# Adding the residual rows of the last tiles: GpSimd's adds in SBUF, or accumulating DMAs in DRAM

## The chip, the core and the metric

The kernel runs on one core of a Trainium2 chip. Five engines run programs of their own and meet only through semaphores: TensorE (matmuls and transposes, into PSUM), VectorE, ScalarE, GpSimd, and SyncE, which here only issues DMAs. A DMA moves data between DRAM and SBUF on 16 DMA engines that all queues share. The metric is the device time of one execution in microseconds. The kernel before takes 1151.06 us, the median of 3 runs (1150.44 to 1151.73).

## The reference

One layer of a hybrid decoder, in float32, for a prompt of 1024 tokens behind 16 meta tokens and for 8 single new tokens (the samples). What matters here is how the layer ends:

```python
mix = jnp.concatenate([ret_out, conv_out], axis=-1) @ w_out
h = h + rms_norm(mix, n_mix_post)
xf = rms_norm(h, n_ffn_pre)
gate, up = jnp.split(xf @ w_ffn_in, [D_FF], axis=-1)
h = h + rms_norm((jax.nn.silu(gate) * up) @ w_ffn_out, n_ffn_post)
```

Each output row is a residual row `h`, which is known before the feed-forward network begins, plus a normed row of its result, which is known only at the end. The outputs concerned are `y_prompt` (1024 rows of 1024) and `y_sample` (8 rows of 1024).

## The kernel before

**Stages.** The input projection, the retention and convolution stage and the output projection take the first 390 us or so. The hand-over (about 385 to 470 us) goes over nine tiles of rows, eight of 128 prompt rows and one of the 8 sample rows: it norms the mix, adds the input rows, which gives `h`, and norms and transposes `h` for the feed-forward network. The network then runs in 11 groups of 256 hidden columns and adds its result, transposed, into `ffn_acc` in SBUF. In the last group the down products come in 24 steps, and the output of finished tiles is worked off between them.

**The residual rows.** A tile's `h` lies in one of three buffers of a ring (`h`, "h_ring" in the trace). SyncE writes it to a scratch tensor in DRAM (`h_scr`, L606; semaphores `s_spill`). When the last product has read its operands (L643 on), SyncE loads the last gain `g_last`, and then all nine tiles of `h` back into `h_fin` (L649, `s_tail`).

**The tail of one tile.** The tiles are taken in `LAST_ORDER = (5, 7, 3, 4, 6, 1, 8, 0, 2)`; o is the place in it, so o = 6 is the tile of the 8 samples. For o = 0 to 6:

1. TensorE transposes eight blocks of `ffn_acc` into a pair of PSUM banks (`out_tile`, L2472, instructions on L2488). Tiles o and o + 2 share a pair, so for o = 2 to 6 TensorE first waits until tile o - 2 is scaled (`s_fsc`). Tiles 0 to 6 are transposed after the down steps 9, 12, 15, 17, 19, 21 and 23.
2. ScalarE squares and sums the rows (L1469).
3. VectorE makes the variance (`out_var`, L1989).
4. GpSimd takes it to the power -1/2 (`out_power`, through L682).
5. VectorE multiplies the rows by that and by the gain, from PSUM into `o_last` (`out_scale`, L1997, then `s_fsc`).
6. GpSimd adds `h_fin` (`out_add`, L955, then `s_y`), for o = 6 VectorE does (L2065, `s_yd`).
7. SyncE stores the tile (`store`, L653).

For o = 7 and 8 there is another way: TensorE multiplies `ffn_acc` with a diagonal matrix of the gain (`gain_tile`, L2555), and VectorE scales and adds in one instruction (`out_finish`, L2007), for o = 8 in two halves of 512 columns, each with its own store.

**What sets the order.** Each engine's order is written out by hand. GpSimd: power 0, then for o = 0 to 4 power o + 1 and add o, then powers 6, 7, 8, and add 5. VectorE, behind the last accumulations: variances 6 and 7, scale 6, variance 8, finish 7, the two finishes of 8, add 6. SyncE's stores go in the order 0 to 4, 7, 8 (two), 5, 6, and each waits for its tile, so a store also waits for all before it. SyncE ends with waits for all outputs.

Of the kernel before, what the change touches and what calls it, by code (L numbers as in the profile page):

```python
# [15 lines left out]
ALU = mybir.AluOpType  # L16
ACT = mybir.ActivationFunctionType
AX_X = mybir.AxisListType.X
F32 = mybir.dt.float32
# [3 lines left out]
D = 1024  # L23
SEQ = 1024
META = 16
NS = 8
# [12 lines left out]
T_OUT = SEQ + NS  # L39
TILES = SEQ // P  # L40
# [30 lines left out]
OUT_TILES = [(i * P, P) for i in range(TILES)] + [(SEQ, NS)]  # L71
# [4 lines left out]
LAST_ORDER = (5, 7, 3, 4, 6, 1, 8, 0, 2)  # L76
# [18 lines left out]
def build(nc, x_prompt, x_sample, state_ret, state_conv, meta, n_mix_pre, n_mix_post, n_ffn_pre,  # L95
# [4 lines left out]
    with ctx:  # L100
# [3 lines left out]
        def sem(name):  # L104
            return ctx.enter_context(nc.semaphore(name))
# [30 lines left out]
        o_last = at("o_last", [P, 9, D], A)  # L136
# [16 lines left out]
        h = [at(f"h_ring{i}", [P, D], B + 4096 * i) for i in range(3)]  # L153
# [33 lines left out]
        h_fin = [at(f"h_fin{t}", [P, D], CTAIL + 4096 * t if t < 5 else x0_at + 4096 * (t - 5)) for t in range(9)]  # L187
# [84 lines left out]
        s_tail = sem("h_back_in")  # L272
# [5 lines left out]
            "ffn_products_done", "p1_copied", "u2_done", "u3_done", "gate2_done", "gate2_silu", "up2_done",  # L278
            "act2_done", "gate1_silu", "up1_done", "act1_done"))
        s_ahi, s_alo, s_down, s_acc = (sem(n) for n in ("act_hi_done", "act_lo_done", "down_done", "acc_added"))  # L280
        s_fT, s_fsc, s_y = (sem(n) for n in (
            "ffn_transposed", "ffn_scaled", "y_done"))
        s_yd, s_yout = sem("y_done_vector"), sem("y_out")

        block = ctx.enter_context(nc.Block())

        h_scr = nc.dram_tensor("h_scratch", [T_OUT, D], F32, kind="Internal").ap()
        v_scr = nc.dram_tensor("v_scratch", [NS, RW], F32, kind="Internal").ap()

        def half_of(t):  # L290

# [201 lines left out]
        def _(sp):  # L493
# [109 lines left out]
            for o, t in enumerate(TILE_ORDER):  # L603
                c0, n = OUT_TILES[t]
                sp.wait_ge(s_h, o + 1)
                sp.dma_start(h_scr[c0:c0 + n, :], h[o % 3][0:n, :]).then_inc(s_spill[o % 3], 16)  # L606
                if 1 <= o and o + 2 < 9:
                    sp.wait_ge(s_hs, o)
                    sp.wait_ge(s_spill[(o - 1) % 3], 16 * ((o - 1) // 3 + 1))
                    load_h(o + 2)  # L610
# [33 lines left out]
            for r in range(3):  # L644
                sp.wait_ge(s_spill[r], 3 * 16)
            sp.dma_start(g_last[:, :], n_ffn_post[0:1, :].to_broadcast([P, D])).then_inc(s_gpre, 16)
            for t in LAST_ORDER:
                c0, n = OUT_TILES[t]
                sp.dma_start(h_fin[t][0:n, :], h_scr[c0:c0 + n, :]).then_inc(s_tail, 16)  # L649
            def store(t, cols):  # L650
                c0, n = OUT_TILES[t]
                dst = y_prompt[0, c0:c0 + n, cols] if t < TILES else y_sample[:, 0, cols]
                sp.dma_start(dst, o_last[0:n, t, cols]).then_inc(s_yout, 16)  # L653

            for o in range(5):
                sp.wait_ge(s_y, o + 1)
                store(LAST_ORDER[o], slice(0, D))
            sp.wait_ge(s_yd, 1)
            store(LAST_ORDER[7], slice(0, D))
            for i in range(2):  # L660
                sp.wait_ge(s_yd, 2 + i)
                store(LAST_ORDER[8], slice(i * 512, (i + 1) * 512))
            sp.wait_ge(s_y, 6)
            store(LAST_ORDER[5], slice(0, D))
            sp.wait_ge(s_yd, 4)
            store(LAST_ORDER[6], slice(0, D))

            sp.wait_ge(s_yout, 10 * 16)
            for i in range(H):
                sp.wait_ge(s_state[i], 32)  # L670
            sp.wait_ge(s_cpout, 16)
# [4 lines left out]
        def _(pool):  # L676
# [269 lines left out]
            def out_power(o):  # L946
                n, q = OUT_TILES[LAST_ORDER[o]][1], 96 + 3 * o
                power(st[0:n, q + 2:q + 3], st[0:n, q + 1:q + 2], s_var, 9 + o + 1, s_rstd)

            def out_add(o):  # L950
                t = LAST_ORDER[o]
                n = OUT_TILES[t][1]
                pool.wait_ge(s_tail, 9 * 16)
                pool.wait_ge(s_fsc, o + 1)
                g.tensor_tensor(o_last[0:n, t, :], o_last[0:n, t, :], h_fin[t][0:n, :], ALU.add).then_inc(s_y, 1)  # L955

            pool.wait_ge(s_gpre, 32)
            g.tensor_tensor(g_diag[:, :, :], g_last[:, :].rearrange("p (k n) -> p k n", k=KT),
                            ident.unsqueeze(1).to_broadcast([P, KT, P]), ALU.mult).then_inc(s_nh, 1)
            out_power(0)  # L960
            for o in range(5):
                out_power(o + 1)
                out_add(o)
            out_power(6)
            out_power(7)
            out_power(8)
            out_add(5)


        @block.scalar  # L970
# [503 lines left out]
        def _(dve):  # L1474
# [526 lines left out]
            def out_finish(o, cols, count):  # L2001
                t = LAST_ORDER[o]
                n, q = OUT_TILES[t][1], 96 + 3 * o
                dve.wait_ge(s_tail, 9 * 16)
                dve.wait_ge(s_rstd, 9 + o + 1)
                dve.wait_ge(s_xT, 9 + count)
                v.scalar_tensor_tensor(out=o_last[0:n, t, cols], in0=ps2[0:n, GAIN_PAIRS[o], cols],  # L2007
                                       scalar=st[0:n, q + 2:q + 3], in1=h_fin[t][0:n, cols],
                                       op0=ALU.mult, op1=ALU.add).then_inc(s_yd, 1)
# [50 lines left out]
            out_finish(7, slice(0, D), 1)  # L2060
            out_finish(8, slice(0, 512), 2)
            out_finish(8, slice(512, D), 2)
            t = LAST_ORDER[6]
            dve.wait_ge(s_fsc, 7)
            v.tensor_tensor(o_last[0:NS, t, :], o_last[0:NS, t, :], h_fin[t][0:NS, :], ALU.add).then_inc(s_yd, 1)  # L2065


        @block.tensor
# [547 lines left out]
```

## Time and profile before

| | us |
|---|---|
| median of 3 runs | 1151.06 |
| lowest, highest | 1150.44, 1151.73 |
| the profiled execution: its own time | 1149.94 |
| its span in the profile | 1148.1 |
| TensorE busy in the span | 1131.3 (99%) |
| VectorE, GpSimd, ScalarE busy | 793.5, 606.9, 442.4 |

The span runs from the first to the last instruction that the profiler saw, and the execution's own time is that plus what lies around it. Times in the rows below are microseconds from the start of the span. PE is TensorE's matmuls, PEld its weight loads, DVE VectorE, ACT ScalarE, POOL GpSimd, SP SyncE; a q behind an engine's name is its sequencer or DMA queue, where the duration of a DMA row is that of issuing it and not of the transfer. L955 is line 955 of the kernel. "Idle before" is the time in which the engine stood still ahead of an instruction, with what ended it.

### The profile page before, as it was taken

To read this page: it belongs to the slowest core of one execution; us is meant where nothing else is said; L and a number is where in the kernel's file an instruction comes from. 1 tells how busy PE (TensorE), PEld (TensorE's weight loads), DVE (VectorE), ACT (ScalarE), POOL (GpSimd) and SP (SyncE) were. 2 spreads that over 40 slices of the span, in tenths; PEclk is the share of its full clock that TensorE was granted. 3 is DMA by queue.
4 is the path that set the end of the run, shared out by engine and by line. 5 is a ranking of instruction groups with operands and counts; after the bars stand their busy time and mean duration, and the time that the engine had idled before them with its cause. 6 is when DMAs were issued, how large, how long until landed. Compare 5 with 4: busy or idle time off the path is not lost.

```text
span 1148.1 us, 22756 instructions
## 1 busy us (share of the span) xinstructions
PE 1131.3 (99%) x8585; PEld 1111.3 (97%) x8585; DVE 793.5 (69%) x1218; ACT 442.4 (39%) x814; POOL 606.9 (53%) x458
## 2 busy tenths in 40 slices
PE   8999999999999999999999999999999999999997
PEld 7999999999999888999999999999999999999997
DVE  6459899963566357776776767685959495958646
ACT  6444444333346455433333242424233333333323
POOL 2066788404123564574746556565657574737416
PEclk9999999999999999999999999999999999999999
DMA  9311111103153531221211111121111212121144
GB/s 297 123 37 56 37 55 38 55 1 104 38 138 102 167 113 71 75 73 42 71 37 55 55 55 55 37 73 37 52 58 37 73 37 73 37 73 37 55 151 164
DMA packets 102359, 84.51 MB, mean 74 GB/s; under 512 B 2722, under 2 KB 89378, under 8 KB 102298
## 3 DMA queue, kind: packets, MB, share of 16 engines
q1 hardware_dynamic: 102258, 83.68, 23.5%
q8 instruction: 36, 0.59, 0.2%
q14 instruction: 17, 0.14, 0.0%
q10 hardware_dynamic: 48, 0.10, 0.0%
HBM read 72.86 MB, written 11.38 MB: 73 GB/s over the span
## 4 chain that ended last, share of the span: by engine, by line
PE 89%; POOL 3%; DVE 3%; issue 2%; DMA 1%; ACT 1%; DVEq 0%; SPq 0%; POOLq 0%; ACTq 0%
PE ps L462 28%; PE ps L464 28%; PE ps L463 28%; DVE w_ring L1828 1%; POOL o_last L955 1%; POOL st L682 1%; PE ps L2182 1%; PE ps L2310 1%; PE ps L2254 1%; PE ps L2311 1%; DMA x_st<-in_x_prompt 1%; PE ps L2201 1%; PE ps L2385 1%; POOL h_ring L873 0%; DVE xn_lo L1504 0%
## 5 line engine op out<-in xcount | busy, mean ns | idle before, releaser
L2025 DVE TENSOR_TENSOR ffn_acc<-ps,ffn_acc 128x516 f32<-128x516 f32 x264 | 183.8, 696 | 8.3 <-PE ps L464 2.5
L462 PE MATMUL ps<-xn_hi,w_hi 128*128 128x350 f32 (+2 forms) x576 | 187.2, 325 | 0.9 <-DVE xn_lo L1504 0.9
L464 PE MATMUL ps<-xn_lo,w_hi 128*128 128x350 f32 (+2 forms) x576 | 185.2, 322 | 0.0
L463 PE MATMUL ps<-xn_hi,w_lo 128*128 128x350 f32 (+2 forms) x576 | 184.9, 321 | 0.0
L462 PE MATMUL ps<-x_hi,w_ring 128*128 128x260 f32 x604 | 170.8, 283 | 1.0 <-DVE e_s L1862 0.8
L464 PE MATMUL ps<-x_lo,w_ring 128*128 128x260 f32 x604 | 170.5, 282 | 0.0
L463 PE MATMUL ps<-x_hi,w_ring 128*128 128x260 f32 x604 | 170.4, 282 | 0.0
L463 PE MATMUL ps<-x_both,w_ring 128*128 128x256 f32 x604 | 170.0, 281 | 0.0
L464 PE MATMUL ps<-x_both,w_ring 128*128 128x256 f32 x604 | 169.7, 281 | 0.0
L462 PE MATMUL ps<-x_both,w_ring 128*128 128x256 f32 x604 | 168.4, 279 | 0.0
L462 PE MATMUL ps<-act_hi,w_ring 128*128 128x258 f32 x560 | 158.1, 282 | 0.4 <-DVE e_s L1877 0.4
L463 PE MATMUL ps<-act_hi,w_ring 128*128 128x258 f32 x560 | 158.0, 282 | 0.0
L464 PE MATMUL ps<-act_lo,w_ring 128*128 128x258 f32 x560 | 157.9, 282 | 0.0
L1828 DVE TENSOR_TENSOR w_ring<-f_raw,w_ring 128x512 fp32r<-128x512 f32 x137 | 105.3, 787 | 57.7 <-ACT w_ring L1305 56.9
L1305 ACT CAST w_ring<-f_raw 128x512 fp32r<-128x512 f32 x157 | 95.0, 619 | 116.8 <-POOL f_raw L826 83.1
L682 POOL TENSOR_TENSOR st<-st,nhalf 128x1 f32<-128x1 f32 (+4 forms) x54 | 37.1, 687 | 181.6 <-DVE st L1722 59.8
L462 PEld LDWEIGHTS ps<-x_hi,w_ring 128*128 128x128 f32 x604 | 113.9, 189 | 2.4 <-DVE w_ring L1828 1.1
L462 PEld LDWEIGHTS ps<-x_both,w_ring 128*128 128x128 f32 x604 | 114.1, 189 | 0.0
L464 PEld LDWEIGHTS ps<-x_both,w_ring 128*128 128x128 f32 x604 | 113.8, 188 | 0.0
L464 PEld LDWEIGHTS ps<-x_lo,w_ring 128*128 128x128 f32 x604 | 113.6, 188 | 0.0
L463 PEld LDWEIGHTS ps<-x_hi,w_ring 128*128 128x128 f32 x604 | 113.5, 188 | 0.0
L463 PEld LDWEIGHTS ps<-x_both,w_ring 128*128 128x128 f32 x604 | 113.2, 187 | 0.0
(281 smaller groups left out, 2737.9 us busy)
## 6 DMA issues: line engine op xcount, KB each, us to landing
f_raw<-in_w_ffn_in SPq DMA_DIRECT2D x44, 512.0 KB, 3.9
raw<-in_w_in SPq DMA_DIRECT2D x24, 512.0 KB, 3.7
f_raw<-in_w_ffn_out SPq DMA_DIRECT2D x22, 512.0 KB, 4.3
x_st<-in_x_prompt SPq DMA_DIRECT2D x8, 512.0 KB, 7.8
h_ring<-in_x_prompt SPq DMA_DIRECT2D x8, 512.0 KB, 3.5
h_scratch<-h_ring SPq DMA_DIRECT2D x8, 512.0 KB, 3.7
h_fin<-h_scratch SPq DMA_DIRECT2D x8, 512.0 KB
out<-o_last SPq DMA_DIRECT2D x7, 512.0 KB
```

Source lines behind the costliest of these rows:

```text
L462: nc.tensor.matmul(out, hi, mhi, start=first, stop=False, skip_group_check=resumes)
L463: nc.tensor.matmul(out, lo, mhi, start=False, stop=False, skip_group_check=resumes)
L464: return nc.tensor.matmul(out, hi, mlo, start=False, stop=last, skip_group_check=resumes)
L682: g.tensor_tensor(dst, src, nhalf[0:src.shape[0], 0:src.shape[1]], ALU.pow).then_inc(done, 1)
L955: g.tensor_tensor(o_last[0:n, t, :], o_last[0:n, t, :], h_fin[t][0:n, :], ALU.add).then_inc(s_y, 1)
L1305: s.copy(w_slot(k, 0, first), w_op(k, first)).then_inc(s_ohi, 1)
L1828: v.tensor_tensor(w_slot(k, 1, first), w_op(k, first), w_slot(k, 0, first).bitcast(F32), ALU.subtract).then_inc(s_olo, 1)
L2025: v.tensor_tensor(a, tile_banks(i), a, ALU.add).then_inc(s_acc, 1)
L2182: ins = mm(ps[:, 4, hh * DH:(hh + 1) * DH], ins_k[0:rows, hh, :], ins_v[0:rows, hh, :], start=True, stop=True)
L2201: ins = mm(ps[:, 2, hh * P:(hh + 1) * P], kT[:, hh, c], qT[:, hh, c], start=True, stop=True)
L2254: ins = mm(ps[0:H * NS, 5, P:2 * P], q_spread[:, j, :], state_sb[:, hh, b, :], start=j == 0, stop=j == H * NS - 1, skip_group_check=True)
L2310: mm(out, ST[:, n % 2, hh, :], vT[:, hh, c], start=True, stop=False)
```

## The change

`h_scr` is gone: SyncE writes a tile's residual rows straight into their place in the output (`y_rows`). In the tail SyncE reloads only the two tiles of o = 7 and 8. For o = 0 to 6 the scaled tile in `o_last` holds no residual; GpSimd issues a DMA with `accum_op=ALU.add`, which adds it to the rows in DRAM. GpSimd first waits, once, for the spills. VectorE's add for the samples and SyncE's stores of tiles 0 to 6 are gone. Accumulates 5 and 6 now stand between powers 6 and 7, and 7 and 8. SyncE's last waits are for three stores and seven accumulates.

```diff
@@ hand-over, SyncE
-                sp.dma_start(h_scr[c0:c0 + n, :], h[o % 3][0:n, :]).then_inc(s_spill[o % 3], 16)
+                sp.dma_start(y_rows(t), h[o % 3][0:n, :]).then_inc(s_spill[o % 3], 16)
@@ tail, SyncE
-            for t in LAST_ORDER:
-                c0, n = OUT_TILES[t]
-                sp.dma_start(h_fin[t][0:n, :], h_scr[c0:c0 + n, :]).then_inc(s_tail, 16)
-            def store(t, cols):
-                c0, n = OUT_TILES[t]
-                dst = y_prompt[0, c0:c0 + n, cols] if t < TILES else y_sample[:, 0, cols]
-                sp.dma_start(dst, o_last[0:n, t, cols]).then_inc(s_yout, 16)
-
-            for o in range(5):
-                sp.wait_ge(s_y, o + 1)
-                store(LAST_ORDER[o], slice(0, D))
+            for t in LAST_ORDER[7:]:
+                sp.dma_start(h_fin[t][:, :], y_rows(t)).then_inc(s_tail, 16)
+
             sp.wait_ge(s_yd, 1)
-            store(LAST_ORDER[7], slice(0, D))
+            sp.dma_start(y_rows(LAST_ORDER[7]), o_last[:, LAST_ORDER[7], :]).then_inc(s_yout, 16)
             for i in range(2):
+                cols = slice(i * 512, (i + 1) * 512)
                 sp.wait_ge(s_yd, 2 + i)
-                store(LAST_ORDER[8], slice(i * 512, (i + 1) * 512))
-            sp.wait_ge(s_y, 6)
-            store(LAST_ORDER[5], slice(0, D))
-            sp.wait_ge(s_yd, 4)
-            store(LAST_ORDER[6], slice(0, D))
-
-            sp.wait_ge(s_yout, 10 * 16)
+                sp.dma_start(y_rows(LAST_ORDER[8], cols), o_last[:, LAST_ORDER[8], cols]).then_inc(s_yout, 16)
+
+            sp.wait_ge(s_yout, 3 * 16)
+            sp.wait_ge(s_yadd, 7 * 16)
@@ tail, GpSimd
             def out_add(o):
+
                 t = LAST_ORDER[o]
-                n = OUT_TILES[t][1]
-                pool.wait_ge(s_tail, 9 * 16)
                 pool.wait_ge(s_fsc, o + 1)
-                g.tensor_tensor(o_last[0:n, t, :], o_last[0:n, t, :], h_fin[t][0:n, :], ALU.add).then_inc(s_y, 1)
-
+                pool.dma_start(y_rows(t), o_last[0:OUT_TILES[t][1], t, :], accum_op=ALU.add).then_inc(s_yadd, 16)
+
+            for r in range(3):
+                pool.wait_ge(s_spill[r], 48)
@@
             out_power(6)
+            out_add(5)
             out_power(7)
+            out_add(6)
             out_power(8)
-            out_add(5)
@@ tail, VectorE
-                dve.wait_ge(s_tail, 9 * 16)
+                dve.wait_ge(s_tail, 2 * 16)
@@
-            t = LAST_ORDER[6]
-            dve.wait_ge(s_fsc, 7)
-            v.tensor_tensor(o_last[0:NS, t, :], o_last[0:NS, t, :], h_fin[t][0:NS, :], ALU.add).then_inc(s_yd, 1)
```

with the function of both:

```python
def y_rows(t, cols=slice(0, D)):
    c0, n = OUT_TILES[t]
    return y_prompt[0, c0:c0 + n, cols] if t < TILES else y_sample[:, 0, cols]
```

## Rows read from the trace of the kernel before

**Rows 1.** The page: engine busy times, and the granted clock in 40 slices
```profile
PE 1131.3 (99%) x8585; PEld 1111.3 (97%) x8585; DVE 793.5 (69%) x1218; ACT 442.4 (39%) x814; POOL 606.9 (53%) x458
...
PEclk9999999999999999999999999999999999999999
```

**Rows 2.** Chain of waits, 1117 to 1149: shares by line, last piece (start, us, what)
```profile
by line: POOL o_last L955 31.9%; issue 19.7%; POOL st L682 12.0%; DVE o_last L2065 4.5%; DVE o_last L2007 3.8%; DVEq L100 3.8%; DVE o_last L1997 2.9%; PE ps L2488 2.4%; DVE ffn_acc L2039 1.8%; PE ps L464 1.2%; PE ps L462 1.1%; PE ps L463 1.
...
1143.33 1.45 DVE o_last L2065
```

**Rows 3.** Timeline of GpSimd: start us, us, instruction, [idle before, and what ended it]
```profile
1119.57 0.55 POOL L682 TENSOR_TENSOR st<-st,nhalf 128x1 f32<-128x1 f32 x1 [6.95 <-DVE st L1989]
...
1127.36 0.55 POOL L682 TENSOR_TENSOR st<-st,nhalf 128x1 f32<-128x1 f32 x1 [0.83 <-DVE st L1989]
1127.88 2.40 POOL L955 TENSOR_TENSOR o_last<-o_last,h_fin 128x1024 f32<-128x1024 f32 x1
1130.23 0.56 POOL L682 TENSOR_TENSOR st<-st,nhalf 128x1 f32<-128x1 f32 x1
...
1138.79 1.06 POOL L682 TENSOR_TENSOR st<-st,nhalf 8x1 f32<-8x1 f32 x2
```

**Rows 4.** Timeline of VectorE, 1129 to 1145
```profile
1129.55 0.14 DVE L1989 TENSOR_SCALAR st<-st 128x1 f32<-128x1 f32 x1
...
1130.89 1.28 DVE L1997 SCALAR_TENSOR_TENSOR o_last<-ps,st,g_last 128x1024 f32<-128x1024 f32 x1 [0.84 <-POOL st L682]
...
1136.61 1.28 DVE L1997 SCALAR_TENSOR_TENSOR o_last<-ps,st,g_last 128x1024 f32<-128x1024 f32 x1 [0.84 <-POOL st L682]
...
1139.43 1.27 DVE L1997 SCALAR_TENSOR_TENSOR o_last<-ps,st,g_last 8x1024 f32<-8x1024 f32 x1 [0.72 <-POOL st L682]
...
1140.69 2.64 DVE L2007 SCALAR_TENSOR_TENSOR o_last<-ps,st,h_fin 128x1024 f32<-128x1024 f32 x3
1143.24 1.54 DVE L2065 TENSOR_TENSOR o_last<-o_last,h_fin 8x1024 f32<-8x1024 f32 x1
```

**Rows 5.** Timeline of TensorE's matmuls, 1132 to 1142
```profile
1132.32 0.85 PE L2488 MATMUL ps<-t_sm,ffn_acc 128*128 128x128 f32 x6 [0.41 <-DVE o_last L1997]
...
1135.14 1.03 PE L2488 MATMUL ps<-t_sm,y_smp 128*8 128x128 f32 x8 [0.34 <-issue]
...
1138.04 1.07 PE L2488 MATMUL ps<-t_sm,ffn_acc 128*128 128x128 f32 x8
...
1138.94 2.84 PE L2555 MATMUL ps<-g_diag,ffn_acc 128*128 128x128 f32 x24
```

**Rows 6.** Timeline of SyncE's issues: three of the stretches with stores
```profile
1126.56 6.95 SPq L653 DMA_DIRECT2D out<-o_last  x3
...
1141.98 1.05 SPq L653 DMA_DIRECT2D out<-o_last  x2
...
1143.36 1.75 SPq L653 DMA_DIRECT2D out<-o_last  x3
```

**Rows 7.** The line of the stores: count, duration of an issue in ns (min/median/max)
```profile
L653 SPq DMA_DIRECT2D out<-o_last x10: 298/332/568, 1126.6 to 1144.8; - x10
```

**Rows 8.** Stretches at the end: engines' busy us, granted clock, DMA share, GB/s
```profile
1142.80:1143.00 0.20, 0.00 (x0) 0.00 (x0) 0.20 (x1) 0.00 (x0) 0.20 (x1) 1.00 1.07 430
...
1146.80:1147.00 0.20, 0.00 (x0) 0.00 (x0) 0.00 (x0) 0.00 (x0) 0.00 (x0) 0.50 1.05 144
```

**Rows 9.** The closing instructions: SyncE leaves its last wait
```profile
L100 SPq COMPARE_BRANCH  x1: 38/38/38, 1147.8 to 1147.8; - x1
```

**Rows 10.** The scratch tensor: its nine spills
```profile
DMA to landing us min/median/max: 2.6/3.7/5.0
```

**Rows 11.** Stretches during the reloads (columns as in rows 8)
```profile
1114.00:1116.00 2.00, 2.00 (x13) 2.00 (x12) 1.00 (x3) 0.00 (x0) 0.00 (x0) 1.00 1.03 420
```

**Rows 12.** Stretch in which the first store's data move
```profile
1127.40:1128.40 1.00, 1.00 (x12) 1.00 (x10) 0.74 (x2) 0.20 (x1) 1.00 (x2) 1.00 0.97 393
```

**Rows 13.** The line that loads the hand-over's input rows (L583): issue to landing
```profile
DMA to landing us min/median/max: 3.2/3.5/5.9
```

More of the change, by code:

```diff
@@ L280, in build @@
         s_ahi, s_alo, s_down, s_acc = (sem(n) for n in ("act_hi_done", "act_lo_done", "down_done", "acc_added"))
-        s_fT, s_fsc, s_y = (sem(n) for n in (
-            "ffn_transposed", "ffn_scaled", "y_done"))
-        s_yd, s_yout = sem("y_done_vector"), sem("y_out")
+        s_fT, s_fsc = sem("ffn_transposed"), sem("ffn_scaled")
+        s_yd, s_yout = sem("y_done"), sem("y_out")
+        s_yadd = sem("y_added_in_dram")
         block = ctx.enter_context(nc.Block())
-        h_scr = nc.dram_tensor("h_scratch", [T_OUT, D], F32, kind="Internal").ap()
         v_scr = nc.dram_tensor("v_scratch", [NS, RW], F32, kind="Internal").ap()
+        def y_rows(t, cols=slice(0, D)):
+            c0, n = OUT_TILES[t]
+            return y_prompt[0, c0:c0 + n, cols] if t < TILES else y_sample[:, 0, cols]
         def half_of(t):
```

## The prediction

> **What bounds the kernel now.** The page's first part comes first: TensorE is busy 99% of the span, and the granted clock is full in every slice [rows 1]. The change adds or removes no matmul, so it can act only where TensorE does not set the end. The chain of waits, cut to the last 31 us, shows where that is: GpSimd's adds of the residual (L955) carry 31.9% of it and its rsqrt steps (L682) 12.0%, with VectorE's add for the sample rows (L2065) as the last piece [rows 2].
>
> Tiles are numbered here by their place in the last order, so 6 is the samples and 7 and 8 are the fused ones. GpSimd's timeline shows how they queue: from 1127.36 to 1139.85 it never rests, a power of 0.55 and an add of 2.4 in turn [rows 3]. From tile 3 on, each power waits behind the add before it. The variance of tile 3 is ready at 1129.69 (VectorE, 1129.55 + 0.14), its power starts at 1130.23, and VectorE sits idle 0.84 before the scale [rows 3, 4]. TensorE then waits 0.41 for that scale, since the next transposes reuse its bank [rows 5]. The same gap of 0.84 to 0.86 stands before the scales of tiles 4 and 5 [rows 4].
>
> The end itself is DMA. VectorE's fused finishes end at 1143.33, its sample add at 1144.78 [rows 4]. SyncE issues two stores from 1141.98 and three from 1143.36 [rows 6]. Their data flow from 1142.8 without a gap until about 1146.95 [rows 8]: 1.57 MB (512 KB for tile 7, twice 256 KB for 8, 512 KB for 5, 32 KB for the samples) in 4.1 us. SyncE leaves its waits at 1147.8, which is 0.85 after the last data [rows 8, 9]. The span closes at 1148.1. The profiled execution's own time is 1149.94, so 1.84 lies around the span; it is 1.1 below the median of 1151.06. I work out a difference and apply it to the median.
>
> **The hand-over (about 390 to 464 us).** The nine spills go to the output in place of a scratch tensor: same queue, sizes and waits, and they land in 2.6 to 5.0 us in this trace [rows 10]. Cost 0. GpSimd's new waits for the spills were satisfied 650 us earlier: 0.
>
> **The reloads.** SyncE reads back two tiles, not nine: 3.2 MB less in 1107 to 1120. TensorE was busy 2.00 of 2.00 us in such a stretch [rows 11], and GpSimd's idle time before the first power was for VectorE (6.95) [rows 3]. Nothing waits for those bytes, so 0, both ways.
>
> **GpSimd, middle of the tail.** An add of 2.39 becomes one DMA issue of unknown length d; no GpSimd DMA is in this trace. Bounds: SyncE's issue of the same 512 KB is 0.30 to 0.57 [rows 7], so 0.3 below; the add it replaces, 2.4, above. It is 128 small items for the reading and for the writing side, and GpSimd's smallest instruction on 128 partitions is 0.55 [rows 3]; I take twice that, 1.1. With d up to about 1.7 GpSimd is free when each variance is ready. Walking forward, with the row's 0.08 from variance to power, 0.55, 0.1, and 1.28 for the scale:
> - tile 3: power 1129.77, not 1130.23, scale ends 1131.7 (0.46 early); TensorE's wait of 0.41 goes.
> - tile 4: variance 0.46 early, and its add wait of 0.5 goes too: scale ends 1134.13 (0.9 early).
> - tile 5: scale ends 1136.56, not 1137.89 (1.33 early).
> - TensorE is then limited by its own work: sample transposes at 1134.45, not 1135.14, last transposes at 1137.1, not 1138.04 [rows 5]. Its last 24 matmuls (2.84) end at 1140.85, not 1141.78.
> - ScalarE's squares follow (0.7 early for 6 and 7, 0.94 for 8).
>
> **GpSimd, end of the tail.** Now two issues stand in front of powers 7 and 8. Power 6 ends 1137.4, DMA(5) follows, power 7 ends at 1137.95 + d. VectorE must first do variance 7, the 1.27 us scale of the samples (to 1139.3) and variance 8, so finish 7 starts at 1139.4 and hides the issue while d is under 1.45. DMA(6) waits for the samples' scale: power 8 ends at 1140.0 + d, and finish 8 could start at 1140.9. With d = 1.1 that is 0.2 late: finishes 8 end at 1142.65, not 1143.33. VectorE's sample add of 1.54, which stood after them, goes.
>
> **The last bytes.** A store's data start 0.82 after its issue (1141.98 to 1142.8; 1126.56 to about 1127.4) [rows 6, 8, 12]. Stores 7, 8a, 8b are issued at 1140.65, 1141.95 and 1142.65. On idle DMA engines their data end at 1144.1, SyncE leaves 0.85 later, 1145.0: 2.8 less than 1147.8. But now the accumulates share the engines.
>
> An accumulate of 512 KB, a microseconds of engine time, is not in this trace either. Lower bound: it costs what a store does, 1.33 (512 KB at 393 GB/s) [rows 12]. Upper: a load and a store one after the other with all their latency, 3.5 + 3.7 = 7.2 (median landings) [rows 10, 13]. It must read the rows in DRAM besides what a store does, and the reloads ran at 420 GB/s, 1.25 for 512 KB [rows 11]. With transfers queued, bandwidths count more than latencies, so 1.25 + 1.33 = 2.6. Six tiles: data of the first at 1125.7 to 1128.3; of the second from 1129.45, and from there the engines have no rest (issues come every 2.4 to 3 us): 1129.45 + 5 x 2.6 = 1142.45. At 1141.5, when store 7 could begin, 0.95 is left, and 2.67 of stores: 1145.1, and 0.85: 1146.0. That is **1.8 less** than 1147.8, so 1151.06 - 1.8 = **1149.3**.
>
> [...]
>
> **Rivals.**
> - *B, the issue is as long as the add (d near 2.4).* [...] Against: it touches no 128x1024 data. The middle gains nothing; power 6 ends 1139.3, DMA(5) 1141.7, power 7 1142.25, DMA(6) 1144.65, power 8 1145.2, finishes 8 at 1146.75, landing 2.35 later, 1149.1: 1.3 slower, 1152.4. At d = 1.9, with the middle's gain still there, the same walk ends at 1146.15, so the two meet 1147.8 at about d = 2.2.
> - *C, the DMA engines fall behind: slower.* Place: the 16 engines from 1129 on. The end is 1129.45 + 5a + 2.67 + 0.85, against 1147.8: from a = 2.96 on the change loses, and from 3.42 (153 GB/s of result) it loses over 2.3 us. For a above 3.75 the first tile joins: a = 3.9 gives 1125.7 + 23.4 + 3.5 = 1152.6, that is 1155.9; a = 7.2 would give some 1176. For it: landings of 3.5 and 3.7 show that latency outweighs bytes, and read-add-write has both in series. Against: stores and loads in the trace run with engines full.
> - *D, the accumulate is nearly free (a under 2.2) and d is short.* Then the end is VectorE's finishes: 2.8 less, with d = 0.9 or below 3.0: 1148.1 to 1148.3. Against it: an extra read of every byte.
> - *The change does not do what it says*: an accumulate could be started late behind a busy ring, which shows as C.
>
> **How the numbers follow.** My case (a 2.2 to 3.1, d to 1.7) holds 0.50 and gives 1148.3 to 1151.7. B 0.14, C from 3.1 up 0.30, D 0.06. A measurement tells about 0.2%, 2.3 us, from no change. Under 1148.76 needs a below 2.5: 0.26 from my case and all of D, 0.32. Slower by over 2.3 us: 0.28 of C and 0.04 of B with a backlog as well, 0.32. The rest, 0.36, is within. The range of 8 in 10 goes from 1148.1 (D) to 1156 (C at a = 3.9); my case alone is 1148.3 to 1151.7.
>
> **What would show it.** GpSimd's queue shows seven DMA issues: their length is d, and above 1.5 the finishes move late. The scales of tiles 3 to 5 should lose their 0.84 idle time, TensorE its 0.41. A stretch table of 1129 to 1142 should show the DMA engines' share near 1; if it is below half, D holds, if SyncE waits last for an accumulate and the share is full past 1146, C. The prediction is wrong if the granted clock or the body before 1106 us moves, or if the first GpSimd DMA costs over 3.2 us: it can start at 1124.17, and power 2 starts at 1127.36.

## The result: slower by 0.27%

| | before | changed |
|---|---|---|
| median, us (10 runs each, same chip) | 1151.02 | 1153.68 |
| lowest to highest | 1149.53 to 1151.73 | 1151.11 to 1155.07 |
| ratio of the changed kernel to the one before | | 1.0027 [1.0019, 1.0034] |
| the profiled execution: its own time, span | 1149.94, 1148.1 | 1152.93, 1151.1 |

The change costs 3.1 us by the ratio, 2.2 to 3.9 by the interval (the two medians are 2.7 apart). The forecast was 1.8 faster. The time lies inside the forecast's range, but the direction is wrong. The slower side was expected from one of the rivals: the DMA engines falling behind.

**The profile after.** The page first: its head, the engines, one DMA queue and one group of DMA issues (count, KB each, median us from issue to landing).

```profile
span 1151.1 us, 22739 instructions
...
PE 1132.1 (98%) x8585; PEld 1111.8 (97%) x8585; DVE 792.2 (69%) x1217; ACT 442.1 (38%) x814; POOL 599.2 (52%) x459
...
q0 software_dynamic: 896, 3.18, 1.6%
...
out<-o_last POOLq DMA_DIRECT2D x6, 512.0 KB, 5.7
```

TensorE is busy for 0.8 us more than in [rows 1] and the span is 3.0 longer, so the difference is idle time of TensorE or lies behind its last matmul. Queue q0 is GpSimd's own and is new: 3.18 MB of accumulates. Its six full tiles land 5.7 us after their issue.

GpSimd's timeline shows where the time goes. Against [rows 3] an issue stands where an add stood.

```profile
1119.09 0.55 POOL L676 TENSOR_TENSOR st<-st,nhalf 128x1 f32<-128x1 f32 x1 [6.66 <-DVE st L1985]
...
1123.65 1.14 POOL L948 DMA_DIRECT2D out<-o_last  x1
...
1127.42 0.90 POOL L948 DMA_DIRECT2D out<-o_last  x1
...
1129.86 0.87 POOL L948 DMA_DIRECT2D out<-o_last  x1
1131.77 0.56 POOL L676 TENSOR_TENSOR st<-st,nhalf 128x1 f32<-128x1 f32 x1 [1.04 <-DVE st L1985]
1135.60 0.92 POOL L948 DMA_DIRECT2D out<-o_last  x1 [3.27 <-issue]
1136.21 0.90 POOL L676 TENSOR_TENSOR st<-st,nhalf 128x1 f32<-128x1 f32 x1
1136.74 1.24 POOL L948 DMA_DIRECT2D out<-o_last  x1
```

Up to power 4 all is early and smooth: each issue takes about 0.9 us (the first 1.14), and GpSimd rests one to two microseconds before each power. Then accumulate 3 stands 3.27 us before it issues. "issue" means that nothing the profile records released it. Tile 3 itself was long scaled. Power 5 is queued behind it, and so is the rest of the tail.

VectorE's timeline shows what that does to tile 5 and the finishes (compare [rows 4]):

```profile
1130.00 1.28 DVE L1993 SCALAR_TENSOR_TENSOR o_last<-ps,st,g_last 128x1024 f32<-128x1024 f32 x1 [0.43 <-POOL st L676]
...
1137.21 1.28 DVE L1993 SCALAR_TENSOR_TENSOR o_last<-ps,st,g_last 128x1024 f32<-128x1024 f32 x1 [2.77 <-POOL st L676]
...
1142.37 1.28 DVE L2003 SCALAR_TENSOR_TENSOR o_last<-ps,st,h_fin 128x1024 f32<-128x1024 f32 x1 [0.46 <-PE ps L2548]
1144.15 1.41 DVE L2003 SCALAR_TENSOR_TENSOR o_last<-ps,st,h_fin 128x512 f32<-128x512 f32 x2 [0.50 <-PE ps L2548]
```

The scale of tile 3 has 0.43 of idle time before it, not 0.84. But the scale of tile 5 comes at 1137.21, after 2.77 idle, where it came at 1136.61. The finishes end at 1144.15 + 1.41 = 1145.56, not 1143.33.

TensorE's timeline (compare the last two of [rows 5]):

```profile
1138.64 1.94 PE L2481 MATMUL ps<-t_sm,ffn_acc 128*128 128x128 f32 x8 [2.02 <-DVE o_last L1993]
1140.37 3.65 PE L2548 MATMUL ps<-g_diag,ffn_acc 128*128 128x128 f32 x24
```

It waits 2.02 us for the scale of tile 5. After that the same eight transposes take 1.94 instead of 1.07, and the same 24 matmuls 3.65 instead of 2.84.

The table by stretches (columns as in [rows 8, 11]: engines' busy us, granted clock, DMA share, GB/s) explains both that and the end:

```profile
1133.00:1134.00 1.00, 1.00 (x10) 0.89 (x10) 1.00 (x3) 0.65 (x2) 0.00 (x0) 1.00 1.07 213
...
1135.00:1136.00 1.00, 1.00 (x11) 1.00 (x10) 0.00 (x0) 0.99 (x2) 0.41 (x1) 1.00 0.00 0
1136.00:1137.00 1.00, 0.62 (x6) 0.43 (x4) 0.00 (x0) 0.91 (x1) 1.00 (x3) 1.00 0.00 0
...
1139.00:1140.00 1.00, 1.00 (x7) 1.00 (x6) 0.70 (x1) 0.00 (x0) 0.98 (x3) 0.50 1.07 213
...
1147.00:1148.00 1.00, 0.00 (x0) 0.00 (x0) 0.00 (x0) 0.00 (x0) 0.00 (x0) 1.00 1.02 383
1148.00:1149.00 1.00, 0.00 (x0) 0.00 (x0) 0.00 (x0) 0.00 (x0) 0.00 (x0) 0.94 0.45 176
1149.00:1150.00 1.00, 0.00 (x0) 0.00 (x0) 0.00 (x0) 0.00 (x0) 0.00 (x0) 0.50 0.14 55
```

From 1135 to 1137 the DMA engines move nothing, in the middle of a stage that has more for them than they can do in time. TensorE's granted clock is 0.50 at 1139; the engine had been idle from 1136.62 to 1138.64 before it. And at the very end the DMA share, which is a mean over the 16 engines, is 0.45 and then 0.14, the busy time of some 7 and then 2 of them: the last stores run out thinly. The closing instruction of [rows 9] comes 2.9 later:

```profile
L100 SPq COMPARE_BRANCH  x1: 38/38/38, 1150.7 to 1150.7; - x1
```

### The profile page after: what moved, and what is told of

It is laid out like the page before. It is cut to its first block, busy times and chain, and to the rows that moved or that the text cites. A ratio compares the mean times of both kernels' runs of the same rounds, so it can differ in the third digit from the quotient of the medians.

```text
span 1151.1 us, 22739 instructions
## 1 busy us (share of the span) xinstructions
PE 1132.1 (98%) x8585; PEld 1111.8 (97%) x8585; DVE 792.2 (69%) x1217; ACT 442.1 (38%) x814; POOL 599.2 (52%) x459
## 3 DMA queue, kind: packets, MB, share of 16 engines
q0 software_dynamic: 896, 3.18, 1.6%
## 4 chain that ended last, share of the span: by engine, by line
PE 84%; DVE 5%; POOL 5%; DMA 2%; issue 2%; ACT 1%; DVEq 0%; POOLq 0%; SPq 0%; ACTq 0%
PE ps L466 26%; PE ps L468 26%; PE ps L467 26%; DMA f_raw<-in_w_ffn_in 2%; DVE w_ring L1824 2%; PE ps L2175 1%; POOL f_sum L811 1%; POOL st L676 1%; POOL f_sum L809 1%; PE ps L2303 1%; PE ps L2247 1%; DVE ffn_acc L2021 1%; PE ps L2304 1%; PE ps L2194 1%; POOL f_raw L812 1%
## 5 line engine op out<-in xcount | busy, mean ns | idle before, releaser
L466 PEld LDWEIGHTS ps<-x_both,w_ring 128*128 128x128 f32 x604 | 114.1, 189 | 0.1
L468 PEld LDWEIGHTS ps<-x_both,w_ring 128*128 128x128 f32 x604 | 113.8, 188 | 0.0
L1522 DVE SCALAR_TENSOR_TENSOR ps<-u,cw,ps 128x1024 f32<-128x1024 f32 x87 | 111.9, 1286 | 1.9
```

The source lines that it names most:

```text
L466: nc.tensor.matmul(out, hi, mhi, start=first, stop=False, skip_group_check=resumes)
L468: return nc.tensor.matmul(out, hi, mlo, start=False, stop=last, skip_group_check=resumes)
L1522: v.scalar_tensor_tensor(out=win if w == 0 else tap_acc, in0=win, scalar=cw[:, ct, w:w + 1], in1=tap_acc, op0=ALU.mult, op1=ALU.add).then_ ...
```

## The theory, and the runs

Theory: accumulate 3 cannot be issued until earlier ones have made room. The kernel gives GpSimd's DMAs a scratch area of 1024 B (`dynamic_dma_scratch_size`), the ring of the expectations below, and all seven accumulates count on one semaphore, so "an earlier one is done" may have to mean "all issued so far are done". What lies in the area (I call it descriptors in the expectations) no run shows; they can only show how many DMAs it has room for. The times fit: accumulate 2 is issued at 1129.86, a landing takes 5.7, and 1129.86 + 5.7 = 1135.56, against the 1135.60 at which accumulate 3 goes. Rivals: the accumulate's engine time alone (rival C of the prediction), TensorE's clock, or the hand-over.

Each experiment was timed in 5 rounds beside the kernel before; e1 to e4 shared a chip, e5 to e8 another, e9 to e11 a third. The body of the kernel ends at slightly different times in single executions (power 0 starts between 1119.1 and 1122.0). To compare profiles I therefore use the **tail**: from the start of power 0 to SyncE's leaving its last wait. Before it is 1147.8 - 1119.57 = 28.2 us [rows 3, 9].

| run | ratio to before [95%] | x 1151, us | power 0 | SyncE leaves | tail, profiled | tail - 28.2 |
|---|---|---|---|---|---|---|
| the change | 1.0027 [1.0019, 1.0034] | +3.1 | 1119.09 | 1150.7 | 31.6 | +3.4 |
| e1_own_sems | 0.9999 [0.9990, 1.0008] | -0.1 | 1120.65 | 1148.0 | 27.35 | -0.9 |
| e2_ring_1344 | 1.0042 [1.0029, 1.0055] | +4.8 | 1121.72 | 1151.8 | 30.1 | +1.9 |
| e3_own_sems_ring | 1.0001 [0.9992, 1.0010] | +0.1 | 1120.43 | 1148.0 | 27.6 | -0.6 |
| e4_four | 0.9992 [0.9983, 1.0001] | -0.9 | 1121.73 | 1148.5 | 26.8 | -1.4 |
| e5_plain | 0.9974 [0.9963, 0.9986] | -3.0 | 1121.53 | 1146.5 | 25.0 | -3.2 |
| e6_three | 0.9983 [0.9974, 0.9992] | -2.0 | 1122.03 | 1149.0 | 27.0 | -1.2 |
| e7_spill_only | 0.9998 [0.9989, 1.0007] | -0.2 | 1120.05 | 1148.2 | 28.15 | 0.0 |
| e8_keep_clock | 1.0025 [1.0015, 1.0036] | +2.9 | 1119.53 | 1150.6 | 31.1 | +2.9 |
| e9_samples_by_vector | 1.0002 [0.9993, 1.0011] | +0.2 | 1120.02 | 1146.9 | 26.9 | -1.3 |
| e10_three_and_half | 0.9984 [0.9975, 0.9993] | -1.8 | 1121.01 | 1147.6 | 26.6 | -1.6 |
| e11_three_again | 0.9992 [0.9983, 1.0002] | -0.9 | 1119.10 | 1146.0 | 26.9 | -1.3 |

Most tails agree with the timing to 1 us, which is about what the intervals allow. e2 (1.9 against 4.8) and e9 (-1.3 against +0.2) agree less well; a single execution has no interval of its own.

### e1_own_sems: a semaphore for each accumulate

```diff
-        s_yadd = sem("y_added_in_dram")
+        s_yadd = [sem(f"y_added_in_dram{o}") for o in range(6)]
...
-                pool.dma_start(..., accum_op=ALU.add).then_inc(s_yadd, 16)
+                pool.dma_start(..., accum_op=ALU.add).then_inc(s_yadd[o % 6], 16)
```

Four small semaphores of the first stage are merged with others here.

> All seven accumulates as in the change, but accumulates 0 to 5 signal a semaphore each (6 shares that of 0). In the changed kernel accumulate 3 stood 3.27 us before it was issued, until the data of all three before it had landed. Theory S (the wait for room counts on the shared semaphore, so it is for the youngest of the accumulates): accumulate 3 now waits for accumulate 0 alone, which lands at about 1130, so it is issued at once at 1132.4; TensorE's wait of 2.0 us and the fall of its clock go; 2 to 3 us faster than the change, 1150.5 to 1151.7. Rival R (the wait is for the whole ring to drain): the 3.3 us stay and the time is that of the change, 1153.7. Rival A (accumulates are simply slow, the DMA engines set the end): the stall goes but the end moves by under 1 us.

Measured: 0.9999. GpSimd's timeline around accumulate 3, and below it the line of all seven issues (shortest, median, longest issue in ns):

```profile
1133.32 0.56 POOL L676 TENSOR_TENSOR st<-st,nhalf 128x1 f32<-128x1 f32 x1 [1.04 <-DVE st L1985]
1133.84 0.89 POOL L948 DMA_DIRECT2D out<-o_last  x1
1135.75 0.57 POOL L676 TENSOR_TENSOR st<-st,nhalf 128x1 f32<-128x1 f32 x1 [1.02 <-DVE st L1985]
```

```profile
L948 POOL DMA_DIRECT2D out<-o_last x7: 626/874/1135, 1125.2 to 1140.4; - x7
```

The wait is gone, with the same scratch area. The finishes end 22.75 us after power 0; in the kernel before it was 1143.33 - 1119.57 = 23.76. So the gain of the middle is real, 1.0 us, and the wait cost (1.0027 - 0.9999) x 1151 = 3.2 us. The two ratios come from different chips, and each has an interval of about 1 us; the profiled tails differ by 31.6 - 27.35 = 4.3. What is left is no gain in the timing, and 0.9 us in the profiled tail.

### e2_ring_1344: more room, one semaphore

```diff
-    nc = _bacc.Bacc(..., dynamic_dma_scratch_size=1024)
+    nc = _bacc.Bacc(..., dynamic_dma_scratch_size=1344)
```

> The change with the scratch for GpSimd's DMA descriptors raised from 1024 to 1344 bytes, one shared semaphore as in the change. [...] Theory S: accumulate 3 is issued without a wait, and the stall moves to accumulate 4, which waits for accumulate 3's landing: about 1139 instead of 1135, power 6 behind it late by some 3 us; the time about that of the change, 1152.5 to 1155. Theory that the ring has nothing to do with it: accumulate 3 still waits 3.3 us at the same place.

Before the run it was only my estimate that 1344 B holds four accumulates and not five.

Measured: 1.0042, GpSimd's timeline:

```profile
1134.92 0.86 POOL L948 DMA_DIRECT2D out<-o_last  x1
1136.83 0.57 POOL L676 TENSOR_TENSOR st<-st,nhalf 128x1 f32<-128x1 f32 x1 [1.05 <-DVE st L1985]
1141.02 0.90 POOL L948 DMA_DIRECT2D out<-o_last  x1 [3.62 <-issue]
```

Accumulate 3 (at 1134.92) goes at once, and now accumulate 4 waits, 3.62 us, until about the landing of the youngest one (1134.92 + 5.7 = 1140.6). This shows that it is room: three accumulates fit in 1024 B and a fourth doesn't, four fit in 1344 B and a fifth doesn't. If room is all that counts, one takes over 1344/5 = 269 B and at most 1344/4 = 336 B, by my estimate. Together with e1 it shows the second half: with one semaphore the wait is for the youngest accumulate, with own ones for the oldest at most, which in e1 had landed some 3.0 us before accumulate 3 was issued (1125.21 + 5.6 = 1130.8, against 1133.84). More room only moved the wait to where it hurts more: powers 6, 7 and 8 stand behind it.

### e3_own_sems_ring: both

```diff
-        s_yadd = sem("y_added_in_dram")
+        s_yadd = [sem(f"y_added_in_dram{o}") for o in range(6)]
...
-    nc = _bacc.Bacc(..., dynamic_dma_scratch_size=1024)
+    nc = _bacc.Bacc(..., dynamic_dma_scratch_size=1344)
```

> Both: own semaphores and 1344 bytes. Theory S: no stall anywhere, the same tail as with own semaphores alone or 0 to 1 us better (accumulates 4 and 5 no longer wait for 1 and 2, which land near 1134 and 1137): 1150 to 1151.5. What is left above my prediction of 1149.3 is then the accumulates' time on the DMA engines (3.0 to 3.1 us each by the queue's share in the changed kernel, against the 2.6 that I took).

Measured: 1.0001, like e1. With own semaphores the room is not felt.

### e4_four: only tiles 1 to 4 accumulate

```diff
+        ADDED = (1, 2, 3, 4)
...
+                if o in ADDED:
+                    pool.dma_start(y_rows(t), o_last[...], accum_op=ALU.add).then_inc(s_yadd, 16)
+                else:
+                    pool.wait_ge(s_tail, 5 * 16)
+                    g.tensor_tensor(o_last[:, t, :], o_last[:, t, :], h_fin[t][:, :], ALU.add).then_inc(s_y, 1)
```

Tiles 0, 5 and 6 are reloaded, added and stored as in the kernel before; 1344 B, one semaphore. The experiment mixes fewer accumulates with the old way for the rest, so it shows what the mixture gives and not what one accumulate costs.

> Accumulates only for tiles 1 to 4, whose adds stood before powers 3 to 6; tiles 0, 5 and the samples are reloaded, added in SBUF and stored as in the kernel before. 1344 bytes, so all four fit in the ring. Theory (GpSimd's adds delayed the powers, and the accumulates' cost is room in the ring plus about 3.05 us of the DMA engines each): powers 3 to 6 come 0.4 to 1.3 us earlier, accumulates are done by 1141, the last stores run on free engines, the end at about 1146.4 against 1147.8: 1.0 to 1.8 us faster than before, 1149.2 to 1150.0. Rival (any GpSimd DMA in the tail slows the last stores): no faster than before, 1151 or more.

Measured: 0.9992, so -0.9 us, with an interval that just reaches no change. The four issues have no wait (accumulate 4 at 1137.33, right behind its power). The finishes end at 1144.33, 22.6 after power 0, as early as in e1, while the DMA engines have 2 x (3.0 - 1.3) = 3.4 us less to do. The tail is only 0.55 shorter than e1's. The likely reason, not tested by itself, is that tile 5 is stored by SyncE again: the last stores are the five of the kernel before, 1.57 MB in place of e1's 1.05, and none of them can start before its tile is finished.

### e5_plain: the same DMAs without the add

```diff
-                pool.dma_start(..., accum_op=ALU.add).then_inc(s_yadd, 16)
+                pool.dma_start(...).then_inc(s_yadd, 16)
```

The kernel leaves out the residual rows of tiles 0 to 6, so it serves for pricing only.

> The changed kernel with accum_op left out of GpSimd's seven DMAs: they overwrite the residual rows, so y is only the scaled tile for all but the fused tiles. One shared semaphore and 1024 bytes as in the change. [...] The end is then VectorE's finishes, as on idle engines in my walk: 2.5 to 3 us faster than before. [...]

That a DMA without the add takes 1.33 us, as a store does [rows 12], and that all seven are issued without a wait at 1024 B, were my estimates.

Measured: 0.9974. It prices the disputed term. Queue totals over the same 35 us (1117 to 1152) of three kernels: packets, MB, share of the 16 engines. The changed kernel:

```profile
q0 software_dynamic: 896, 3.18, 54.0%
q1 hardware_dynamic: 432, 1.05, 7.6%
```

e1, which has no wait:

```profile
q0 software_dynamic: 896, 3.18, 51.6%
```

e5, the same bytes as plain stores, and its issues on GpSimd's queue:

```profile
q0 software_dynamic: 896, 3.18, 22.9%
```

```profile
L948 POOL DMA_DIRECT2D out<-o_last x7: 561/576/825, 1126.1 to 1141.3; - x7
```

Six tiles and 32 KB are 6.06 tiles. An accumulate of 512 KB takes 0.540 x 35 / 6.06 = 3.1 us of all engines in the changed kernel, 0.516 x 35 / 6.06 = 3.0 in e1, and a plain store 0.229 x 35 / 6.06 = 1.32. On the mean the add in DRAM makes a store 2.3 times as long.

This mean hides two rates, and the prediction's 2.6 has to be held against the right one. The shares add up the times of packets, and packets can overlap: the share goes above 1.00 (1.06 below, 1.07 in the changed kernel). Bytes against time say more. Two stretches of e1, whose second accumulate is issued at 1128.98:

```profile
1130.00:1132.00 2.00, 2.00 (x19) 1.95 (x18) 1.58 (x5) 0.75 (x3) 1.12 (x2) 1.00 0.87 104
1132.00:1144.00 12.00, 9.72 (x85) 9.17 (x84) 9.05 (x16) 5.22 (x10) 6.27 (x10) 1.00 1.06 199
```

Where accumulates follow one another, they run at 199 GB/s, and the 0.524 MB of a tile take 2.63 us, twice the plain store's 1.32. Ahead of that, where the second accumulate starts with nothing queued behind it, the engines are nearly as busy (0.87) but move only 104 GB/s: 0.21 MB in 2 us, for which the later rate needs 1.0 us. So this start costs 1.0. The changed kernel has the same two rates: 199 GB/s from 1130 to 1134.5, but 82 in the first microsecond of its transfers (1125), and 111 and 164 in the two behind the hole (from 1137). By the same working the start behind the hole costs 0.6, which comes on top of the wait itself. What makes the start slow, the runs don't show.

The add also makes the landing longer, 5.6 us against 2.9, and the issue, 0.87 against 0.58. In the kernel's time the add in DRAM costs 0.9999 - 0.9974 = 0.0025, or 2.9 us (e1 against e5, from two chips, each ratio with an interval of about 1 us; by the profiled tails 2.35). All the rest of the change, with plain stores, would be worth 3.0 us. No DMA of e5 waits for room. Its fourth is issued at 1134.72, 2.43 us after the third, sooner than the median landing of 2.9; so three plain stores do not seem to fill the 1024 B. How much room one takes wasn't measured.

### e6_three and e11_three_again: only tiles 1 to 3

```diff
-        ADDED = (1, 2, 3, 4)
+        ADDED = (1, 2, 3)
...
-    nc = _bacc.Bacc(..., dynamic_dma_scratch_size=1344)
+    nc = _bacc.Bacc(..., dynamic_dma_scratch_size=1024)
```

The diff is against e4. The tiles that are not in `ADDED` go the old way.

> Accumulates only for tiles 1, 2 and 3, at 1024 bytes with one semaphore: three fit, so nothing waits. Tiles 0, 4, 5 by GpSimd's add, samples by VectorE's, as before. Add 4 stands where GpSimd has 2.4 us before power 6 is needed. Theory: the tail is that of the kernel with four (27.2 us from power 0 to the end of the span, before 28.5), so 1.0 to 1.5 us faster than before. Rival: if accumulates in the tail cost the end by their DMA time, this is faster than with four by their 3 us less 1.3 of a store; if add 4 delays power 6, it is slower than with four by up to 0.5.

> The kernel with three accumulates once more, on this chip and beside this batch, to hold the 0.9983 (0.9974 to 0.9992): within that interval if the gain is real; at 1.0 if it was the chip.

Measured: 0.9983 and, in another batch, 0.9992; no wait for room in either. In e11 the DMA engines even rest before the last stores (the stretch table, share next to last):

```profile
1140.00:1141.00 1.00, 0.15 (x2) 0.00 (x0) 0.93 (x3) 0.00 (x0) 1.00 (x1) 1.00 0.00 0
```

The share is 0.00 while VectorE is busy 0.93 of the microsecond with its last work. So there the finishes and the stores behind them set the end, not the accumulates. Both ratios and both profiles (tails of 27.0 and 26.9) point to a gain of 1 to 2 us over the kernel before. The interval of e6 lies wholly below 1; that of e11 just reaches it (1.0002).

### e7_spill_only: the hand-over alone

```diff
-                sp.dma_start(h_scr[c0:c0 + n, :], h[o % 3][0:n, :]).then_inc(s_spill[o % 3], 16)
+                sp.dma_start(y_rows(t), h[o % 3][0:n, :]).then_inc(s_spill[o % 3], 16)
...
-                sp.dma_start(h_fin[t][0:n, :], h_scr[c0:c0 + n, :]).then_inc(s_tail, 16)
+                sp.dma_start(h_fin[t][0:n, :], y_rows(t)).then_inc(s_tail, 16)
```

This is the kernel before, with its spills and its nine reloads through the output instead of the scratch tensor.

> The kernel before with one part of the change: the spills go to their place in the output, and all nine tiles are reloaded from there; adds and stores as before. I priced this at nothing: 0 within 0.1%. If the output tensor were slower to write or read than the scratch tensor, landings of the spills would be above 3.7 us median and the time longer.

Measured: 0.9998, tail 28.15 against 28.2. The hand-over and the place of the residual rows cost nothing that the timing can see (its interval is 0.1% to either side).

### e8_keep_clock: TensorE kept busy

```diff
-            gain_tile(7, 0, KT // 2)
+            for _ in range(3):
+                gain_tile(7, 0, KT // 2)
```

The first half of tile 7's product is made three times, with the same result, in the time in which TensorE waited.

> The changed kernel, with TensorE doing the first half of tile 7's gain product three times in place of once (the same values again): 1.8 us of matmuls in the 2.0 us in which it waited for tile 5's scale. In the changed kernel the granted clock fell to half during that wait, and the 8 transposes and 24 matmuls after it took 1.94 + 3.65 us, against 1.07 + 2.84 before. Theory: the clock stays, these take 3.9 again, the finishes end 1.5 us earlier; the time falls by up to that, 1152.2 to 1153. Rival: the DMA engines, with the accumulates behind the ring's wait, set the end anyway: within 0.5 us of 1153.7.

Measured: 1.0025. TensorE's timeline, and then the stretches at the end:

```profile
1139.20 1.07 PE L2481 MATMUL ps<-t_sm,ffn_acc 128*128 128x128 f32 x8 [0.37 <-DVE o_last L1993]
1140.10 2.84 PE L2548 MATMUL ps<-g_diag,ffn_acc 128*128 128x128 f32 x24
```

```profile
1141.00:1142.00 1.00, 1.00 (x11) 1.00 (x10) 0.68 (x3) 0.42 (x2) 0.58 (x1) 1.00 1.01 188
...
1148.00:1149.00 1.00, 0.00 (x0) 0.00 (x0) 0.00 (x0) 0.00 (x0) 0.00 (x0) 0.50 0.96 373
```

The clock stays at 1.00 while TensorE works (the 0.50 at 1148 is long after its last matmul), and the two groups take their old 1.07 and 2.84. The finishes end 1144.49 - 1119.53 = 24.96 after power 0, against 1145.56 - 1119.09 = 26.47: 1.5 us sooner. The tail is only 0.5 shorter and the ratio practically the same. So the fallen clock was a consequence that lay nearly off the path. At 1148 the DMA engines are still at 0.96; they, busy with accumulates that came late, set the end.

### e9_samples_by_vector: the last accumulate back on VectorE

```diff
-            out_add(6)
...
+            t = LAST_ORDER[6]
+            dve.wait_ge(s_fsc, 7)
+            v.tensor_tensor(o_last[0:NS, t, :], o_last[0:NS, t, :], h_fin[t][0:NS, :], ALU.add).then_inc(s_yd, 1)
```

This is e1, and in addition the sample rows are reloaded, added by VectorE at the end and stored by SyncE. It was to tell whether the small accumulate causes the thin end of the transfers.

> Own semaphores (accumulates 0 to 5, one each), but the sample rows as in the kernel before: reloaded, added by VectorE after its last finish, stored by SyncE. In the run with own semaphores, and more in the changed kernel, the last 0.5 to 2 us of the stores ran on a few DMA engines only (share 0.28 to 0.13). Theory: the accumulate of 8 rows, which does not spread like one of 128, is what leaves some engines behind; without it the share falls at once and the end comes 0.3 to 0.7 us earlier, less 0.2 for VectorE's add: ratio to before 0.9994 to 0.9998. Rival: the stores lag on single engines because they share them with big accumulates; then the tail on few engines stays as it was and the time is that of own semaphores, 0.9999.

Measured: 1.0002. The end of the transfers in half-microseconds, in e1 and then in e9:

```profile
1146.50:1147.00 0.50, 0.00 (x0) 0.00 (x0) 0.00 (x0) 0.00 (x0) 0.00 (x0) 0.63 0.81 311
1147.00:1147.50 0.50, 0.00 (x0) 0.00 (x0) 0.00 (x0) 0.00 (x0) 0.00 (x0) 0.50 0.28 107
```

```profile
1145.50:1146.00 0.50, 0.00 (x0) 0.00 (x0) 0.00 (x0) 0.00 (x0) 0.00 (x0) 0.50 1.02 393
1146.00:1146.50 0.50, 0.00 (x0) 0.00 (x0) 0.00 (x0) 0.00 (x0) 0.00 (x0) 0.50 0.22 82
```

In e9 the share falls from 1.02 to 0.22 in half a microsecond and is 0.00 in the next; in e1 it goes from 0.81 to 0.28 and 0.01. But the timing shows no gain, and each is one profile. GpSimd's queue has 896 packets in e1 and 864 in e9: 32 for the 8 rows, and 864 / 6 = 144 for each tile of 128. How they lie on the 16 engines the traces don't show. Inconclusive: why the transfers run out thinly stays open.

### e10_three_and_half: three tiles and half of tile 5

```diff
+            pool.dma_start(y_rows(t, left), o_last[:, t, left], accum_op=ALU.add).then_inc(s_yadd, 16)
+            g.tensor_tensor(o_last[:, t, right], o_last[:, t, right], h_fin[t][:, right], ALU.add).then_inc(s_y, 1)
```

As e6; in addition the left 512 columns of tile 5 are accumulated, and GpSimd adds only the right ones, 1.25 us in place of 2.35 (1344 B).

> The kernel with three accumulates, and the left 512 columns of tile 5 accumulated too, between powers 7 and 8 (1344 bytes, so that four fit); GpSimd adds only the right half after power 8 and SyncE stores 256 KB in place of 512. The DMA engines stood idle 1.8 us before the last stores, and 1.57 MB then took 4.05 us. Theory: the half accumulate (1.5 us) runs in that gap, the last stores are 1.31 MB, 0.65 us less: ratio to before about 0.9977 where three alone gave 0.9983. Rival: it starts late and shares the engines with the stores: no gain over three, or a tail on few engines.

Measured: 0.9984, beside 0.9992 of e11 in the same batch: 0.9 us apart, inside the intervals. Not shown to be better than three tiles.

## Why the prediction was wrong, step by step

- **The hand-over: 0. The reloads: 0.** Right for the hand-over (e7: 0.9998). The reloads weren't undone alone; nothing in the trace waits for them.
- **GpSimd's issue, d = 1.1.** Measured 0.90 by the median of the changed kernel (0.60 to 1.24), 0.87 by that of e1, the first 1.14 in both. The guess was a little long; rival B (d near 2.4) is refuted.
- **The middle of the tail.** Right as far as it got: the scale of tile 3 waits 0.43 rather than 0.84, and TensorE's 0.41 is gone. In e1 the finishes end 1.0 us earlier relative to power 0; 0.68 were forecast.
- **"From there the engines have no rest (issues come every 2.4 to 3 us)."** This is the step that failed. It takes for granted that GpSimd may issue as far ahead as it likes. Accumulate 3 had to wait 3.27 us for room, the DMA engines stood empty from 1135 to 1137, power 5 and all behind it came late, and the end too. Price: 3.2 us by the timing (e1 against the change). The prediction had a "busy ring" in its last rival, but without a place, a price or a point from which it decides. It put it down as showing like C, and it does not: C has engines that are full throughout, this has a hole in them.
- **The accumulate, a = 2.6.** As the rate of accumulates that follow one another it was right: 2.63 in e1. As the price of each of the five in the sum it was too low. The step above counts the engines as working at their full rate from the second accumulate on, but that one starts slowly (104 GB/s in 2 us), which costs 1.0 us and stood in the sum at nothing; the mean is 3.0, and 3.1 in the changed kernel. In e1 the last data end about 1147.2, 26.5 us after power 0, where 1145.1 - 1119.57 = 25.5 were forecast. The slow start (1.0) explains the difference; the samples' accumulate, the thin end and 5 x 0.03 add some 0.5 by my estimate, and the second accumulate's data start about 0.5 earlier than forecast, since the issue is shorter. What is left of the forecast 1.8 is a tail 0.9 shorter than before by the profile and 0.1 by the timing. The prediction's own formula with the mean of 3.0 is just past its break-even of 2.96. That the timing of e1 comes out at just that is in part luck, as its profile shows 0.9. Against the plain store of e5 the accumulate takes 2.63 / 1.32 = 2.0 times as long where accumulates follow one another, and 3.0 / 1.32 = 2.3 times by the mean of packet times, with the slow starts in it. The forecast made a of a read and a write, 1.25 + 1.33; that the read is the reason for the factor, no run here shows.
- **The last bytes.** The 2.67 for 1.05 MB of stores is right (7.6% of 35 us = 2.66). The 0.85 from the last data to SyncE's leaving about holds in e1 too (1147.2 to 1148.0), but the changed kernel's last data are few: from 1148 on the stores ran out at a share of 0.45 and then 0.14.
- **The rivals.** B and D are refuted (d = 0.9; a = 2.63 at the least, where D needs under 2.2). C has the right place and, without the wait, about the right size by the timing: the DMA engines lose what the middle gains. The loss of 3.1 us is not C's, which would need a = 3.6. It is C's break-even plus the wait for room.
- **The range.** 1153.68 lies within 1148.1 to 1156, but that is luck: the upper part stood for engines that are slow throughout, not for a hole in their work.

So the expected gain went like this: the 1.0 us that the finishes gained, and what the stores could have gained behind it, was eaten by DMA engines that need 2.0 times as long for an accumulate as for a store in a steady flow, and 2.3 times with its slow start (e1, e5). A new wait on GpSimd turned the draw into a loss (e1, e2). The version with accumulates for tiles 1 to 3 only is faster than the changed kernel and probably than the one before: as many as fit without a wait, early enough that the engines are free again for the last stores. It measured 0.9983 and 0.9992.

## What to carry to other kernels

An accumulating DMA takes an add off a compute engine (here 2.40 us of GpSimd against an issue of 0.87), but it is paid in DMA time, here two stores each while they follow one another, and 2.3 on the mean. Count that time against the stores that end the kernel, and use it only for the early tiles. Ask also how often the flow has to start anew: a start cost 0.6 to 1.0 us here. Before queuing several DMAs on GpSimd, find out how many fit in its scratch area (here three accumulates in 1024 B, four in 1344 B) and what must land before there is room again. Give each DMA in flight a semaphore of its own (e1: no wait), or keep their number to what fits (e6: no wait), for every instruction behind a waiting issue is late with it. A gap marked "issue" in front of a DMA on an engine that has its data is the sign (3.27 us here), and a DMA share of 0.00 in a stage that should be full of transfers is the second.

## What the runs showed of the hardware

- An accumulate of 512 KB from SBUF into DRAM takes 2.63 us where accumulates follow one another (199 GB/s, in e1 and in the changed kernel), and 3.0 to 3.1 us of all 16 DMA engines on the mean; it lands 5.6 to 6.3 us after its issue (medians of the runs). The same bytes as a plain store from GpSimd take 1.32 and 2.9.
- The start of a flow of accumulates is slow: 104 GB/s at a share of 0.87 in 2 us of e1, 82 and 111 in single microseconds of the changed kernel; worked out against 199 GB/s a start costs 0.6 to 1.0 us. The cause is open.
- GpSimd's issue of a DMA of 128 rows: median 0.87 to 0.90 us for an accumulate (0.60 to 1.24, the first 1.14) and 0.58 for a plain store (the first 0.82). SyncE's are 0.30 to 0.57 [rows 7].
- Room for GpSimd's DMAs: three accumulates of 128 rows fit in 1024 B (the changed kernel) and four in 1344 B (e2). The next then waits, 3.27 and 3.62 us, until about the landing of the youngest on the same semaphore; with a semaphore for each nothing waits (e1, e3).
- TensorE's granted clock was 0.50 at 1139, after 2.02 us without a matmul, and 1.00 in e8, where its wait was 0.37. The eight transposes took 1.94 against 1.07.
- Behind the accumulates the last plain stores ran out thinly: a share of 0.45 and then 0.14 from 1148 to 1150 in the changed kernel, 0.28 from 1147 to 1147.5 in e1. The cause is open.
